# HGRN mixer: key panels first, then queries; value and gate panels between the levels of the recurrence

### What does this kernel compute?

```python
def _hgrn2_mixer(h, w_in, o_gain, w_out, lower_bound):
    q, f, i, g = jnp.split(h @ w_in, [fd, 2 * fd, 2 * fd + vd], axis=-1)
    q = jax.nn.silu(q)
    forget = lb + (1.0 - lb) * jax.nn.sigmoid(f32)
    log_f = jnp.log(jnp.maximum(forget, TINY))
    k = (1.0 - lb) * jax.nn.sigmoid(-f32)
    o = _gla_chunk_scan(q, k, i, log_f)       # att[t,s] = sum_k q[t] k[s] exp(b[t] - b[s]), b = cumsum(log_f)
    o = _rmsnorm(o, o_gain.reshape(HG_HEADS, HG_DV))
    return (o * jax.nn.silu(g)) @ w_out

def expert_block(args):                       # PEER: 128 experts for each token
    act = jax.nn.gelu(jnp.einsum('td,thkd->thk', hb, u[ib]), approximate=False)
    return jnp.einsum('thk,thkd->td', gb * act, v[ib])
```

### Which lines change?

The projection's panels run in the order 2, 3, 0, 1 (keys, queries), then the recurrence begins; panels 4, 5, 6 and 7 run on TensorE after levels 1, 2, 4 and 5. The order of the weight loads and of the uses of `PP` follows. ScalarE's logarithm comes after panel 3; the gates are copied out of PSUM raw, and their Silu is one operation on 1024 columns after the exponentials, with a semaphore of its own. The beats of the mixer's steps are set anew; those of the routing stay.

```diff
+HG_ORDER = (2, 3, 0, 1, 4, 5, 6, 7)
+HG_AFTER = {1: 4, 2: 5, 4: 6, 5: 7}
 def panels_of(turn):
-    first = [("in", j) for j in range((8, 9, 12)[kind])]
+    first = [("in", j) for j in (HG_ORDER, range(9), range(12))[kind]]
 def pp_uses(turn):
     if kind == 0:
+        out = out[2:4] + out[0:2]
         out += [("self", f) for f in range(2)]
-        out += [("level", n, f) for n in range(len(LEVELS)) for f in range(2)]
+        for n in range(len(LEVELS)):
+            out += [("level", n, f) for f in range(2)]
+            if n in HG_AFTER:
+                out += [("in", HG_AFTER[n])]
 def beats_of(turn):
-        for j in range(8):
-            b["in", j] = 9 + 6 * j
-        b |= {"sig": 33, "forget": 34, "ln": 38, "log": 40, "self": 57, "self_take": 59}
+        for n, j in enumerate(HG_ORDER[:4]):
+            b["in", j] = 9 + 7 * n
+        b |= {"forget": 24, "ln": 28, "log": 30, "self": 41, "self_take": 43}
         for n in range(len(LEVELS) + 1):
-            at = 60 + 8 * n
+            at = 45 + 9 * n
+            if n in HG_AFTER:
+                b["in", HG_AFTER[n]] = at + 3
             b |= {("diff", n): at - 4, ("exp", n): at - 2, ("prod", n): at, ("pair", n): at + 2, ("pick", n): at + 5}
-        b |= {"o": 124, "o_take": 126, "o_sum": 128, "o_root": 129, "y": 130, "y_turn": 133, "y_take": 135}
-        b |= {("out", 0): 137, ("out", 1): 143, ("rest", 0): 142, ("rest", 1): 148}
+        b |= {"o": 118, "o_take": 120, "o_sum": 122, "o_root": 123, "y": 124, "y_turn": 127, "y_take": 129}
+        b |= {("out", 0): 132, ("out", 1): 138, ("rest", 0): 137, ("rest", 1): 143}
 # TensorE
-                for j in range(8):
-                    panel((T, "in", j), B["in", j], j < 4)
+                for j in HG_ORDER[:4]:
+                    panel((T, "in", j), B["in", j], True)
...
+                    if n in HG_AFTER:
+                        panel((T, "in", HG_AFTER[n]), B["in", HG_AFTER[n]], False)
 # ScalarE
-                for j in range(8):
+                for j in HG_ORDER[:4]:
...
-                    elif j < 6:
-                        act.activation(HV[:, half], ps, ACT.Copy).then_inc(free, 1)
-                    else:
-                        act.activation(HG[:, half], ps, ACT.Silu).then_inc(free, 1)
-                    if j == 4:
+                    if j == 3:
                         at(B["ln"])
...
                     act.activation(HE[n % 3], src, ACT.Exp).then_inc(exp_ready, 1)
+                    if HG_AFTER.get(n - 1) in (4, 5):
+                        j = HG_AFTER[n - 1]
+                        ps, free = take(T, "in", j)
+                        act.activation(HV[:, (j - 4) * PANEL:(j - 3) * PANEL], ps, ACT.Copy).then_inc(free, 1)
+                    if HG_AFTER.get(n - 1) in (6, 7):
+                        j = HG_AFTER[n - 1]
+                        ps, free = take(T, "in", j)
+                        act.activation(HG[:, (j - 6) * PANEL:(j - 5) * PANEL], ps, ACT.Copy).then_inc(free, 1)
...
+                for j in (6, 7):
+                    slot, use = PP_N[T, "in", j]
+                    act.wait_ge(pp_free[slot], use + 1)
+                act.activation(HG, HG, ACT.Silu).then_inc(g_ready, 1)
                 at(B["o_take"])
 # VectorE
-                for j in (6, 7):
-                    slot, use = PP_N[T, "in", j]
-                    dve.wait_ge(pp_free[slot], use + 1)
+                dve.wait_ge(g_ready, due(g_ready))
                 dve.tensor_tensor(HO, HO, HG, ALU.mult).then_inc(y_ready, 1)
```

More of the change, by code:

```diff
@@ L362, in trunk @@
         pair_ready = sem("pair_ready")
+        g_ready = sem("g_ready")
         att_ready = sem("att_ready")
@@ L903, in hgrn @@
                         act.activation(HQ[:, half], ps, ACT.Silu).then_inc(free, 1)
-                    elif j < 4:
+                    else:
                         act.activation(HK[:, half], ps, ACT.Sigmoid, scale=-1.0).then_inc(sig_ready, 1)
                         act.activation(HE[0][:, half], ps, ACT.Sigmoid).then_inc(free, 1)
-                    elif j < 6:
-                        act.activation(HV[:, half], ps, ACT.Copy).then_inc(free, 1)
-                    else:
-                        act.activation(HG[:, half], ps, ACT.Silu).then_inc(free, 1)
-                    if j == 4:
+                    if j == 3:
                         at(B["ln"])
```

### What did one profiled run look like?

One profiled execution on the slowest core, in us unless ns is written; L12 is line 12 of the kernel. 1 busy time (PEld: TensorE's weight loads), 2 busy tenths in 40 slices (PEclk: granted clock), 3 DMA queues, 4 the chain that ended last, 5 costly groups with the idle time before them and its releaser, 6 DMA issues.

```text
span 3595.4 us, 29301 instructions
## 1 busy us (share of the span) xinstructions
PE 2705.6 (75%) x9449; PEld 1468.2 (41%) x9449; DVE 2404.4 (67%) x4981; ACT 670.4 (19%) x1386; POOL 2042.5 (57%) x2062
## 2 busy tenths in 40 slices
PE   7647787777786787678787787877778687874578
PEld 5544444333442355253353533535335343441123
DVE  3495859756678576763568545686778758696664
ACT  2112311112112131111111111112221222120111
POOL 0044764757546574564645646455674647647776
PEclk9778999899998999899898899998988899997988
DMA  7279999999989999899999999999999999989999
GB/s 267 82 275 383 408 402 361 388 403 408 400 329 404 404 409 398 327 401 402 407 397 370 402 402 406 398 370 402 405 403 401 344 401 408 401 303 398 409 410 370
DMA packets 431095, 1353.23 MB, mean 376 GB/s; under 512 B 35376, under 2 KB 35616, under 8 KB 430944
## 3 DMA queue, kind: packets, MB, share of 16 engines
q0 software_dynamic: 295280, 1074.26, 76.5%
q1 hardware_dynamic: 129712, 262.22, 19.4%
q10 hardware_dynamic: 5952, 14.88, 1.2%
HBM read 1350.17 MB, written 1.05 MB: 376 GB/s over the span
## 4 chain that ended last, share of the span: by engine, by line
DMA 34%; DVE 23%; PE 21%; POOL 15%; issue 7%; ACT 0%; DVEq 0%; SPq 0%; PEldq 0%; POOLq 0%; ACTq 0%
DMA ring<-in_pk_v,idx 15%; POOL ring L517 15%; DMA ring<-in_pk_u,idx 10%; PE VA L538 7%; DMA wring<-in_hg_w_in 6%; DVE ring L1092 6%; PE PP L599 5%; PE PP L605 4%; DVE nidx L1363 2%; DVE small L1363 2%; DMA wring<-in_rt_w_in 2%; DVE val L1360 2%; DVE small L1360 1%; DVE acc L1098 1%; DVE one L1409 1%
## 5 line engine op out<-in xcount | busy, mean ns | idle before, releaser
L538 PE MATMUL VA<-ring,diag 128*128 128x512 f32 x3072 | 1556.4, 646 | 536.3 <-DMA ring<-in_pk_v,idx 524.9
L1092 DVE CUSTOM_DVE_ANT_0 ring<-ring,HP 128x1024 f32<-128x1024 f32 x1024 | 1232.5, 1219 | 736.2 <-DMA ring<-in_pk_u,idx 723.5
L517 POOL DMA_INDIRECT ring<-in_pk_v,idx x1024 | 1029.6, 1006 | 895.1 <-PE VA L538 457.1
L517 POOL DMA_INDIRECT ring<-in_pk_u,idx x1024 | 1006.9, 983 | 640.7 <-issue 266.0
L538 PEld LDWEIGHTS VA<-ring,diag 128*128 128x128 f32 x3072 | 583.4, 203 | 1365.5 <-DMA ring<-in_pk_v,idx 731.1
L599 PE MATMUL PP<-hT,wring 128*128 128x128 f32 x3584 | 451.4, 290 | 106.2 <-DMA wring<-in_hg_w_in 61.7
L599 PEld LDWEIGHTS PP<-hT,wring 128*128 128x128 f32 x3584 | 447.5, 207 | 139.8 <-DMA wring<-in_hg_w_in 55.7
L849 ACT ACTIVATE diag<-ident,act_v 128x128 f32<-128x128 f32 x768 | 279.9, 395 | 968.3 <-PE VA L538 790.0
L1098 DVE SCALAR_TENSOR_TENSOR acc<-ring,act_v,acc 128x1024 f32<-128x1024 f32 x256 | 328.8, 1284 | 192.9 <-DMA ring<-in_pk_v,idx 184.5
L605 PE MATMUL PP<-wring,hT 128*128 128x512 f32 x800 | 367.8, 615 | 45.4 <-DMA wring<-in_hg_w_in 24.1
L605 PEld LDWEIGHTS PP<-wring,hT 128*128 128x128 f32 x800 | 156.5, 198 | 251.9 <-issue 190.9
(11 more groups left out here) (200 smaller groups left out, 1533.2 us busy)
## 6 DMA issues: line engine op xcount, KB each, us to landing
wring<-in_hg_w_in SPq DMA_DIRECT2D x32, 2048.0 KB, 19.7
wring<-in_pk_w_q SPq DMA_DIRECT2D x32, 2048.0 KB, 21.2
wring<-in_rt_w_in SPq DMA_DIRECT2D x24, 2048.0 KB, 20.3
wring<-in_at_w_in SPq DMA_DIRECT2D x18, 2048.0 KB, 20.4
wring<-in_hg_w_out SPq DMA_DIRECT2D x8, 2048.0 KB, 21.2
ring<-in_pk_u,idx POOLq DMA_INDIRECT x1024, 13.7
ring<-in_pk_v,idx POOLq DMA_INDIRECT x1024, 14.1
wring<-in_rt_w_out SPq DMA_DIRECT2D x8, 2048.0 KB, 21.8
```

The lines of the kernel that those rows point to most:

```text
L517: pool.indirect_dma_start(ring[:, r, :], None, src, bass.IndirectOffsetOnAxis(ap=idx[:, turn % TILES, n:n + 1], axis=0), element_offset=tu ...
L538: last = pe.matmul(VA[:, c * PANEL:(c + 1) * PANEL], diag[:, (done - 1) % DIAGS, :], ring[:, beat % RING, c * PANEL:(c + 1) * PANEL], star ...
L1092: dve.tensor_tensor_reduce(ring[:, r, :], ring[:, r, :], HP[:, :], 1.0, 0.0, ALU.mult, ALU.add, act_v[:, t, n:n + 1]).then_inc(u_used, 1)
```

### What were the times without the change?

| | |
|---|---|
| time, median of 3 (range) | 3589.77 us (3589.39 to 3592.89) |
| the profiled execution: time, span | 3597.2 us, 3595.4 us |
| PE busy | 2705.6 us (75%) |
| DVE busy | 2404.4 us (67%) |
| ACT busy | 670.4 us (19%) |
| POOL busy | 2042.5 us (57%) |
| HBM read | 1350.17 MB, 376 GB/s over the span |
| mean granted TensorE clock | 0.902 |
| chain that ended last | DMA 34%, DVE 23%, PE 21%, POOL 15%, issue 7% |

### What did the forecast say?

TensorE was taken to bound the first turn's panel stage, and DMA to be full in the shared turns, taken as even. 28.8 - 19 = 10 us off 3589.8 gave 3580 us, range 3564 to 3593 us.

### Did it help?

Change in run time: -0.35%.

| | before | changed |
|---|---|---|
| time, median of 8 runs (range) | 3595.03 us (3589.39 to 3601.64) | 3581.22 us (3578.93 to 3586.69) |
| ratio to before, 95% interval | | 0.9965 [0.9955, 0.9975] |
| profiled execution: time, span | 3597.2, 3595.4 us | 3578.93, 3577.1 us |
| first routed index written | 190.0 us | 173.0 us |

The ratio is 12.6 us of 3595.03 us, with an interval of 9.0 to 16.2 us; the medians differ by 13.8 us.

What follows compares the result with a forecast made beforehand.

Steps and rivals of the forecast that it cites:

- 28.8 us taken from the path: First turn, before any gather: key panels first, value and gate panels no longer hold back the first level, 28.8 us saved.
- About 4.8 us: First turn's levels: net cost of each value or gate panel placed between two levels, four costing 19 us.
- the 1.8 us: First turn's levels: added to each panel's cost for a slow start and a wait for its PSUM bank, about 1.8 us.
- The clock, at 1.7 us a level: First turn's levels: the level behind a panel runs at a faster clock, 2.0 us against 3.7, saving 1.7 us.
- the granted clock of the levels as 0.50: TensorE's granted clock was taken as 0.50 in the levels, against 0.9 to 1.0 in the panels.
- I take them as even: Three turns shared with gathers: DMA at full share, 400 to 409 GB/s, same bytes, so no gain or loss.
- the prediction's way to a slower kernel: Shared turns: panels overfill TensorE, ring rows come late, some 7 us lost each, 3601 us; slower by over 0.2%: chance 0.13.

### Why was the prediction right in size, and which of its steps missed?

The prediction gave 3580 us, 10 us less, with turn 0's foreground as the only source and the shared turns (1, 6 and 7, which run beside the gathers) even. Measured were 12.6 us less (ratio 0.9965 [0.9955, 0.9975]). The main cause is the one it named: in turn 0, which runs before any gather, the value and gate panels no longer stand between the key panels and the recurrence. The first routed index came at 173.0 us instead of 190.0 us, and with the change in turn 0 alone the kernel took 3575.93 us against 3592.82 us (ratio 0.9955, 16.2 us). Two steps missed, in opposite directions, so that the total came out near is in part luck.

**28.8 us taken from the path, the time of the four value and gate panels (52.0 to 80.8 us) ahead of the levels: right.** The first level's matmuls started at 56.1 us instead of 85.3 us, 29.2 us earlier. This needs both halves of the change. With the queries ahead of the keys in turn 0 the forget chain lay open from 52.4 to 64.6 us, the first level began at 67.9 us, and the first index came at 184.2 us, 11.2 us later than with the whole change. With the keys first but all panels ahead of turn 0's levels it came at 191.2 us, and nothing was gained.

**"About 4.8 us" for each panel among the levels, 19 us for four: too high by 8 us.** The 4.8 us were 7.0 us of panel, less 2.3 us of idle time, plus 1.8 us for a slow start and a wait for the panel's PSUM bank, less 1.7 us for the next level at a faster clock. From the start of the first level's matmuls to the end of the last one's it took 38.7 us before (85.34 to 124.01) and 49.7 us after (56.12 to 105.84): 11.0 us more. The failed term is the 1.8 us, 7.2 us for four. It didn't arise: the panels took 7.01 to 7.20 us, each right behind a level's matmuls, and not behind idle time as the two output panels did that the term was read from (15.9 us for both instead of 14.0, and the prediction charged it to each panel). A panel with the level behind it took 8.9 us (64.29 to 73.18), where a level alone came every 5.8 us on average. The other part is the first level: it ran fast too (2.05 us instead of 3.80), so five of seven levels were fast and not four. That differs between executions: in two more kernels with the same turn 0 the first level took 2.05 and 2.86 us. So 4 x (7.0 - 2.3) = 18.8 us of panel time that idle time didn't cover, less 8.5 us for the seven levels (24.9 us of matmuls on the chain before, 16.4 us with the change), gives 10.3 us, and 11.0 were measured. Of the 29.2 - 11.0 = 18.2 us gained at the end of the last level, 17.0 us reached the first index; the output panels took 16.9 us instead of 15.9.

**The clock, at 1.7 us a level: right, and nearly as large as the idle time that the panels fill (4 x 2.3 = 9.2 us).** In the kernel before, TensorE idled 2.3 us before each level after the first, and a level's matmuls took 3.0 to 3.8 us. The prediction took the granted clock of the levels as 0.50, TensorE's lower level of 1.2 GHz, from a window that starts at 120 us, with the last of the seven; over all seven it was 0.59, between that and the 1.00 of 2.4 GHz. With panels among them it was 0.93 and the matmuls behind a panel took 1.85 us. Eight useless matmuls after each level of the kernel before, in its idle time, raised it to 0.95 and brought the first index from 190.0 to 182.8 us (ratio 0.9986 [0.9977, 0.9996]). The stretch of the levels fell from 38.7 to 30.4 us. So the clock, with no panel moved, is worth some 8 us in this stretch. The Trainium skill, "TensorE: Matmul & The Clock Gate", section "What's actually happening", puts it so: "the default state is throttled, and activity releases the throttle". The run with the useless matmuls agrees, with 0.95 against 0.59.

**"I take them as even", the shared turns: wrong by about 5 us.** With the change in turns 1, 6 and 7 alone the kernel took 3599.38 us against 3592.82 us (ratio 1.0013 [1.0003, 1.0023], 4.7 us slower). With all panels ahead of the levels in turn 0, so that nothing is gained there, and the change elsewhere, it was 7.5 us slower (1.0021 [1.0011, 1.0030]). The traces place the loss. In four kernels with the change in turns 6 and 7 (whose foregrounds run beside the gathers of turns 5 and 6) these two turns took 423.3 to 426.0 us; in four without it, 421.0 to 422.9 us; the means differ by 2.4 us a turn. Other turns, with the same code in all kernels, differ by up to 4.2 us between traces, so the weight is on the eight values that all lie above the other eight, and not on a single pair.

The loss is there before the routing ends, and even when its first index is written: this came 317.9 to 321.8 us after the turn's start with the change and 316.0 to 317.7 us without it. In turn 5 the last index came at 385.1 to 388.2 us with it and 382.4 to 384.1 us without, and from there to the end of the turn it was 38 to 39 us in the changed kernel, in the one before and in the one with the shared part alone. The windows of 40 us around the last index, 360 us into turn 5, before:

```profile
2776.10:2816.10 40.00, 31.56 (x60) 12.62 (x60) 32.92 (x88) 9.82 (x20) 22.14 (x20) 0.85 0.79 280
```

and changed:

```profile
2756.30:2796.30 40.00, 28.67 (x51) 11.21 (x52) 36.31 (x97) 7.69 (x17) 21.23 (x19) 0.83 0.72 242
```

VectorE is still busy with the routing (36.3 us against 32.9 us of 40), and DMA is at 0.72 of its share instead of 0.79. The changed kernel is the extreme here: in the other runs the share is 0.78 with the change in turn 5 and 0.77 to 0.81 without it. In turn 6, 320 us in, it is 0.85 to 0.87 with it and 0.89 or 0.90 without. In all windows up to 360 us the share was 1.02 or 1.03, and the bytes were the same in both kernels (402 GB/s on average). The step failed because it read a DMA share of 1.03 in two stretches as the bound of the whole turn: the same bytes take the same time only where DMA is full, and near the end of a turn it is not. There the gathers waited for VectorE to free slots of `ring`, and not for indices: from 360 to 440 us into turn 5 GpSimd waited 14.2 us for VectorE before and 18.1 us in the changed kernel, and the next turn's first gather was issued 28 and 27 us after the last index.

What makes the routing late is not settled. What GpSimd waited for before it could issue a gather, 200 to 300 us into turn 5 (us in total, times, longest), before:

```profile
POOL ring L517 <- PE VA L538: 13.0, 7, 4.3
```

and changed:

```profile
POOL ring L528 <- PE VA L549: 17.6, 11, 3.9
```

Over turns 5 and 6 this wait for TensorE was 15.9 to 20.2 us in the four kernels with the change and 9.7 to 13.8 us in the four without; in the 200 us ahead of that it was shorter with the change, 32.1 to 34.8 us against 37.0 to 40.7 us. That fits the prediction's way to a slower kernel (the panels overfill TensorE among the levels and slots of `ring` come free late, 7 us a turn, 3601 us) in direction, at 2.4 us in each of two turns; but DMA was at its full share in that stretch in all of them, so the wait by itself cost no bytes. In turn 1 no loss shows (468.5 us from the first index to the turn's end, 470.7 us before). With the value and gate panels ahead of the levels again in the shared turns, at the beats of before, and turn 0 as changed, turns 5 and 6 were back at 421.7 and 422.4 us, and the ratio was 0.9955. That it is TensorE that delays the routing is not shown: the beats of the mixer's steps and the gates' Silu moved with the panels, and no run parted them.

**The sum.** 17.0 us earlier at the first index, less 4.7 us in the shared turns, is 12.3 us; measured were 12.6 us. The fit is closer than the numbers allow: the measured gain has an interval of 9.0 to 16.2 us, the loss one of 1.1 to 8.3 us, and its second measurement was 7.5 us. Each miss was larger than the 2.6 us by which the total was off: 7 us too little for turn 0, 5 us too little for the loss.

### What carries over to other kernels?

Find the stretch where nothing is shared, here the first 240 us before the steady gathers: work taken from its path showed up at the end (16.2 us of the kernel for an index 18.8 us earlier), while the same edit beside the gathers gained nothing and cost about 5 us. When a chain alternates between engines, price a filler against the idle time it fills and against the clock it keeps up; behind an idle gap the same matmuls took 3.0 to 3.8 us instead of 1.85 in most levels. Test an edit that acts in several places in each of them apart: here turn 0 alone gained 16.2 us and the whole change 12.6 us.

### What did the runs show of the hardware?

- With idle gaps of 2.3 to 2.7 us between bursts of 3.0 to 3.8 us, TensorE's granted clock was 0.59 over the seven levels (84 to 124 us of the kernel before). With the gaps filled by matmuls it was 0.95 (84 to 120 us). Useless work in front of useful work made the kernel 0.14% faster.
- A table load of ScalarE took 1.28 us and the exponential began 0.01 us after its end (83.24 and 84.53 us in the run with no panel among turn 0's levels). The Trainium skill, "ScalarE: Activation LUTs", section "What ACT_TABLE_LOAD costs", has 1283 ns for the load, which agrees, and 2.66 us in all with a drain. Here the whole switch on the chain was 1.3 us, and the measurement decides.
